# Feed-forward blocks that run on into each other, with the adaLN products of units 12 to 35 inside the gate products

## The diff under test

The loop over blocks and steps becomes one list of (block, tile); the down products of a tile always stand behind the gate and up products of the next item of that list, which may belong to the next block. The step of a block that holds only down products is left out, but for the last block. In blocks 1 to 8 of the first feed-forward, one adaLN unit rides in each of the steps 1, 2 and 3: its two halves take a bank of the down products' ring each, and each of their 8 matmuls stands behind one matmul of a gate product. VectorE adds the bias for each half by itself (48 small steps instead of 8 pairs).

```diff
-    for b in range(NBLK):
...
-        for step in range(ntt + 1):
...
-            if step < ntt:
-                o.put("gu", which, b, tiles[step], 0, bank=(rings["A"].next(), rings["A"].next()))
...
-                if step >= 1:
-                    o.put("dn", which, b, tiles[step - 1], m, bank=rings["DN"].next())
...
-        elif which == 0 and 12 + 3 * (b - 1) < 36:
-            us = range(12 + 3 * (b - 1), 15 + 3 * (b - 1))
-            bank = rings["C"].next()
-            ada_order(o, us, bank)
-            o.put("adaev", us[0], 3, bank=bank)
...
+    items = [(b, step) for b in range(NBLK) for step in range(ntt)]
+    prev = None
+    for cur in items + [None]:
+        b, step = cur if cur else (NBLK, 0)
...
+        riders = []
+        if which == 0 and 0 < b < 9 and 1 <= step <= 3:
+            riders = [(12 + 3 * (b - 1) + step - 1, bb) for bb in range(2)]
+
+        def gate_up(jj):
+            gu = ("gu", which, b, tiles[step], jj)
+            if riders:
+                o.rider[gu] = ("adap",) + riders[jj]
+            o.put(*gu, bank=(rings["A"].next(), rings["A"].next()))
+            if riders:
+                o.put(*o.rider[gu], bank=rings["DN"].next())
+                if jj == 1:
+                    o.give_back("ada", riders[jj][0])
...
+        for m in range(8):
+            if m == 4 and cur:
+                gate_up(1)
+                pump(2)
+            if prev:
+                o.put("dn", which, prev[0], tiles[prev[1]], m, bank=rings["DN"].next())
...
+        if cur and step == ntt - 1:
+            o.give_back("ffg", which, b)
+            o.give_back("ffu", which, b)
...
+        if prev and prev[1] == ntt - 1:
+            o.give_back("ffd", which, prev[0])
...
-            def dense(b, w, cs, t, i, done):
+            def dense(b, w, cs, t, i, done, rider=None):
                 n = TT_ALL[t][1]
                 for kc in range(8):
                     q.wait_ge(*MOD_AT[i, kc])
                     mm = e.matmul(bank_ap(b)[:, 0:n], lhsT=w[:, kc, cs], rhs=xnview(kc, t),
                                   start=kc == 0, stop=kc == 7)
+                    if rider:
+                        _kind, u, bb = rider
+                        if kc == 0:
+                            take_bank(BANK[rider], sig["mod"], ADA_AT[u, bb])
+                            unit_landed(q, ("ada", u))
+                        am = e.matmul(bank_ap(BANK[rider])[:, 0:2],
+                                      lhsT=unit_view(("ada", u))[:, kc, bb * 128:(bb + 1) * 128],
+                                      rhs=CONDB[:, kc, :], start=kc == 0, stop=kc == 7)
+                        if kc == 7:
+                            am.then_inc(sig["adap"], 1)
                 mm.then_inc(done, 1)
...
+            def adap(u, bb):
+                k = 2 * u + bb
+                q.wait_ge(sig["ld_bada"], 16)
+                q.wait_ge(sig["adap"], after("adap", u, bb))
+                e.tensor_scalar(out=MODT[:, k, :], in0=bank_ap(BANK["adap", u, bb])[:, 0:2],
+                                scalar1=BADA[:, k:k + 1], scalar2=None, op0=ALU.add).then_inc(sig["mod"], 1)
```

More of the change, by code:

```diff
@@ L151, in __init__ @@
         self.bank = {}
+        self.rider = {}
         self.wseq = self.weight_sequence()
@@ L269, in ff_order @@
     ntt = len(tiles)
-    for b in range(NBLK):
-        first = b == 0 and which == 0
-        last = b == NBLK - 1
-        for step in range(ntt + 1):
-            while side and side[0][0] <= step and not last:
-                pump(1)
-            if step < ntt:
-                o.put("gu", which, b, tiles[step], 0, bank=(rings["A"].next(), rings["A"].next()))
[L278 to L281, removed]
-                    bank = rings["C"].next()
[L283 to L289, removed]
-                if step >= 1:
-                    o.put("dn", which, b, tiles[step - 1], m, bank=rings["DN"].next())
[L292 to L305, removed]
-        elif which == 0 and 12 + 3 * (b - 1) < 36:
-            us = range(12 + 3 * (b - 1), 15 + 3 * (b - 1))
-            bank = rings["C"].next()
-            ada_order(o, us, bank)
-            o.put("adaev", us[0], 3, bank=bank)
-        if which == 0 and b == 9:
-            for i in range(3, 9):
-                o.put("der", i)
@@ new lines, in ff_order @@
+    items = [(b, step) for b in range(NBLK) for step in range(ntt)]
+    prev = None
+    for cur in items + [None]:
+        b, step = cur if cur else (NBLK, 0)
+        first, last = which == 0 and b == 0, b >= NBLK - 1
+        while side and side[0][0] <= step and not last:
+            pump(1)
+        riders = []
[10 more added lines that the diff above has]
+                    o.give_back("ada", riders[jj][0])
+        if cur:
+            gate_up(0)
+            pump(3)
+            if first and step + 1 < ntt:
+                run_all(norm_order(o, NORMS[step + 1], rings["B"]))
+            if first and step == 1:
+                bank = rings["C"].next()
+                ada_order(o, range(8, 12), bank)
+                o.put("adaev", 8, 4, bank=bank)
+                o.put("der", 2)
+        for m in range(8):
[4 more added lines that the diff above has]
+                o.put("dn", which, prev[0], tiles[prev[1]], m, bank=rings["DN"].next())
+                if which == 1 and prev[0] == NBLK - 1:
+                    o.put("out", tiles[prev[1]], m)
+                pump(3 if last else 2)
+        if cur and step == ntt - 1:
+            o.give_back("ffg", which, b)
+            o.give_back("ffu", which, b)
+        if prev and which == 0 and prev[0] == NBLK - 1:
+            t = tiles[prev[1]]
+            if t < 4:
+                o.put("spill", t)
+            side.append((prev[1], norm_order(o, NORMS[5 + t], rings["B"], gap=4)))
+        if prev and prev[1] == ntt - 1:
+            o.give_back("ffd", which, prev[0])
+            if which == 0 and prev[0] == 0:
+                o.put("mixconst")
+            if which == 0 and prev[0] == 9:
+                for i in range(3, 9):
+                    o.put("der", i)
+        prev = cur
@@ L529 @@
     "sq_a sq_p sq_v stat ln rstd sc_v sc_p xn_a xn_v "
-    "ada mod der gate up sil hb dn y "
+    "ada adap mod der gate up sil hb dn y "
     "qk qsq qst qln qrs qn kcast v vst vb "
@@ L687, in xnview @@
             return XN[:, c, t0:t0 + n]
-        SQ_AT, SC_AT, MOD_AT, PS_AT = {}, {}, {}, {}
+        SQ_AT, SC_AT, MOD_AT, PS_AT, ADA_AT = {}, {}, {}, {}, {}
         cnt = Count()
@@ L703, in build_program @@
                 PS_AT[st] = cnt.add("ps")
+            elif st[0] == "adaev":
+                k = cnt.add("ada")
+                for u in range(st[1], st[1] + st[2]):
+                    ADA_AT[u, 1] = k
+            elif st[0] == "adap":
+                ADA_AT[st[1:]] = cnt.add("ada")
         ADA_GROUPS = [st[1:] for st in o.steps if st[0] == "adaev"]
@@ L734, in unit_done @@
             if tag[0] == "ada":
-                return sig["ada"], after("ada", tag[1])
+                if tag[1] < 12:
+                    return sig["ada"], after("ada", tag[1])
+                return sig["adap"], after("adap", tag[1], 1)
             if tag[0] in ("ffg", "ffu"):
@@ L822, in ada @@
                 if u == group:
-                    take_bank(b, sig["mod"], after("adaev", group, units))
+                    take_bank(b, sig["mod"], ADA_AT[u, 1])
                 q.wait_ge(sig["condb"], 1)
@@ L850, in gu @@
                 unit_landed(q, ("ffg", which, b))
-                dense(bg, unit_view(("ffg", which, b)), cs, t, norm_of(2 * which, t), sig["gate"])
+                dense(bg, unit_view(("ffg", which, b)), cs, t, norm_of(2 * which, t), sig["gate"],
+                      o.rider.get(("gu", which, b, t, jj)))
                 take_bank(bu, sig["hb"], k)
@@ L1238, in adaev @@
                 ev.then_inc(sig["mod"], 1)
+            def adap(u, bb):
[4 more added lines that the diff above has]
+                                scalar1=BADA[:, k:k + 1], scalar2=None, op0=ALU.add).then_inc(sig["mod"], 1)
             def der(i):
                 src = MODT[:, i * 8:(i + 1) * 8, :]
-                q.wait_ge(sig["mod"], next(after("adaev", g, n) for g, n in ADA_GROUPS if g <= 4 * i + 3 < g + n))
+                q.wait_ge(sig["mod"], ADA_AT[4 * i + 3, 1])
                 if i % 3 == 0:
@@ L1471, in wo @@
                                        op0=ALU.mult, op1=ALU.add).then_inc(sig["wo"], 1)
-            do = dict(sq=sq, sc=sc, mod=mod, adaev=adaev, der=der, gu=gu, dn=dn, mixconst=mixconst, qkn=qkn,
+            do = dict(sq=sq, sc=sc, mod=mod, adaev=adaev, adap=adap, der=der, gu=gu, dn=dn, mixconst=mixconst, qkn=qkn,
                       vones=vones, v=v, ppad=ppad, phalo=phalo, p=p, psum=psum, pedge=pedge, pdiff=pdiff, cpv=cpv,
```

## The computation

```python
mod = silu(cond) @ w_ada + b_ada          # 9 x 1024 numbers: shift, scale, gate of three stages
h = rms_norm(x) * (1 + sc1) + sh1
a, u = split(h @ w_ff1_in)                # 2 x 2816 columns
x = x + 0.5 * g1 * ((silu(a) * u) @ w_ff1_out)
h = rms_norm(x) * (1 + sc2) + sh2
...                                       # pool mixer, attention, gated merge
x = x + g2 * (merged @ w_out)
h = rms_norm(x) * (1 + sc3) + sh3
x = x + 0.5 * g3 * swiglu2(h)             # a second feed-forward like the first
```

## Where the time went without the edit

| what | value |
|---|---|
| median of 3 runs | 1683.85 us (1682.64 to 1684.1) |
| the profiled execution's own time | 1680.3 us |
| its span on the slowest core | 1678.4 us |
| TensorE busy | 1517.8 us, 90% |
| VectorE busy | 948.3 us, 57% |
| ScalarE busy | 493.0 us, 29% |
| GpSimd busy | 159.1 us, 9% |
| granted TensorE clock, mean of the slowest core | 0.962 |
| chain that ended last, share of TensorE | 79% |

### One profiled run, no edit

How to read it: one execution, slowest core, us unless ns; L and a number is a source line. 1 busy time by engine, 2 the same in 40 slices (tenths; PEclk the granted TensorE clock), 3 DMA queues, 4 the chain that set the end, 5 groups by cost and what they waited for, 6 DMA issues and landing times.

```text
span 1678.4 us, 25279 instructions; the slowest of 8 cores (1673.0 to 1678.4 us)
## 1 busy us (share of the span) xinstructions
PE 1517.8 (90%) x8548; PEld 693.4 (41%) x8548; DVE 948.3 (57%) x1646; ACT 493.0 (29%) x739; POOL 159.1 (9%) x235
## 2 busy tenths in 40 slices
PE   1679999999999996688888998999999999999998
PEld 1234444444444442233444444444334444444443
DVE  2256566555675565455546564455466666666666
ACT  2551111101111016665746566044421011111110
POOL 2231000000000013300000000021200000000000
PEclk9889999999999998799999899999999999999999
DMA  9905432344323422347325265574222222222005
GB/s 176 246 10 92 76 55 41 56 76 76 53 41 58 76 70 109 88 88 170 66 58 136 86 139 128 121 170 76 51 38 38 38 38 38 38 39 38 13 1 201
DMA packets 35786, 134.68 MB, mean 80 GB/s; under 512 B 5072, under 2 KB 5200, under 8 KB 33616
## 3 DMA queue, kind: packets, MB, share of 16 engines
q0 software_dynamic: 22560, 79.88, 29.3%
q1 hardware_dynamic: 13104, 53.18, 9.4%
HBM read 191.95 MB, written 20.97 MB: 127 GB/s over the span
## 4 chain that ended last, share of the span: by engine, by line
PE 79%; DVE 6%; DMA 5%; issue 4%; ACT 4%; POOL 1%; DVEq 0%; ACTq 0%; POOLq 0%; SPq 0%
PE ps L815 48%; PE ps L864 18%; PE ps L1053 3%; DMA arena<-wts 3%; PE ps L1042 3%; DVE arena L1271 3%; PE ps L896 2%; PE ps L842 1%; ACT arena L1097 1%; PE ps L988 1%; PE ps L1011 1%; DMA arena<-xin 1%; DVE arena L1215 1%; POOL arena L1503 1%; DMA arena<-ebias 1%
## 5 line engine op out<-in xcount | busy, mean ns | idle before, releaser
L815 PE MATMUL ps<-arena 128*128 128x512 bf16 (+1 forms) x4096 | 919.2, 378 | 24.5 <-DMA arena<-wts 6.9
L815 PEld LDWEIGHTS ps<-arena 128*128 128x128 bf16 x4096 | 403.7, 100 | 485.8 <-issue 71.5
L1271 DVE SCALAR_TENSOR_TENSOR arena<-ps,arena 128x512 f32<-128x512 f32 (+1 forms) x792 | 512.6, 713 | 6.5 <-PE ps L864 6.1
L864 PE MATMUL ps<-arena 128*128 128x512 bf16 (+1 forms) x1584 | 381.2, 370 | 42.0 <-DVE arena L1271 23.7
L1108 ACT ACTIVATE arena<-ps 128x512 f32<-128x512 f32 (+1 forms) x198 | 113.5, 574 | 861.4 <-PE ps L815 861.3
L1263 DVE TENSOR_TENSOR arena<-arena,ps 128x512 bf16<-128x512 f32 (+1 forms) x198 | 130.3, 658 | 413.8 <-PE ps L815 386.9
L864 PEld LDWEIGHTS ps<-arena 128*128 128x128 bf16 x1584 | 144.0, 98 | 250.1 <-issue 114.6
L1488 POOL DMA_DIRECT2D arena<-wts x150 | 80.3, 540 | 1234.6 <-PE ps L815 1003.4
L1097 ACT ACTIVATE arena<-arena 128x512 bf16<-128x512 f32 (+1 forms) x108 | 80.4, 776 | 43.2 <-DVE arena L1215 23.3
L1215 DVE TENSOR_TENSOR arena<-arena 128x512 f32<-128x512 f32 (+1 forms) x92 | 60.9, 683 | 52.3 <-ACT arena L1088 36.1
L1173 ACT ACTIVATE arena<-ps 128x1024 bf16<-128x1024 f32 (+2 forms) x96 | 76.6, 829 | 20.6 <-PE ps L988 20.4
(11 more groups left out here) (85 smaller groups left out, 655.6 us busy)
## 6 DMA issues: line engine op xcount, KB each, us to landing
arena<-wts POOLq DMA_DIRECT2D x150, 512.0 KB, 8.1
arena<-xin SPq DMA_DIRECT2D x8, 1024.0 KB, 13.4
xspill<-arena SPq DMA_DIRECT2D x4, 2048.0 KB, 6.7
arena<-xspill SPq DMA_DIRECT2D x4, 2048.0 KB, 15.3
yoT<-arena SPq DMA_DIRECT2D x32, 256.0 KB, 2.1
arena<-ebias SPq DMA_DIRECT2D x12, 640.0 KB, 4.7
arena<-ebias SPq DMA_DIRECT2D x8, 768.0 KB, 4.9
nkT<-arena SPq DMA_DIRECT2D x8, 256.0 KB, 2.5
```

The costliest lines, as they stand in the source:

```text
L815: mm = e.matmul(bank_ap(b)[:, 0:n], lhsT=w[:, kc, cs], rhs=xnview(kc, t), start=kc == 0, stop=kc == 7)
L864: mm = e.matmul(bank_ap(bk)[:, 0:n], lhsT=w[:, jj, m * 128:(m + 1) * 128], rhs=HB[:, HB_TURN[which, b, t] % 2, jj, 0:n], start=jj == 0, st ...
L1271: e.scalar_tensor_tensor(out=xview(m, t), in0=bank_ap(BANK["dn", which, b, t, m])[:, 0:n], scalar=DER[:, 6 * which + 2, m, cond:cond + 1], ...
```

## Expected

TensorE was taken to bound both feed-forward phases, losing time at block boundaries. Savings of 37 + 4 + 16 + 12 less 15 for small products made 54 us, predicting 1630 us, range 1616 to 1652.

## On the chip

The edit saved 2.8% of the run time.

The changed kernel takes 1636.08 us at the median, the kernel before 1683.24 us beside it: a ratio of 0.9721, with a 95% interval of 0.9703 to 0.9738. The 1630 us forecast were 6 us too low, inside the range of 1616 to 1652. The ratio leaves out one of its four executions, at 1746.74 us, in which four cores ran at a lower granted clock (0.88 to 0.90). The span of the profiled execution (1636.12 us) on its slowest core is 1634.6 us.

What follows compares the result with a forecast made beforehand.

Steps and rivals of the forecast that it cites:

- The second feed-forward: Block boundaries of the second feed-forward: 24 down products take 6.81 us instead of 5.18; ten boundaries at 1.63 give 16 us.
- The eight inner boundaries of the first feed-forward: Boundaries with adaLN products, first feed-forward: 4.63 us waiting for VectorE's adds and 1.28 us adaLN products go, 37 us.
- The clock's 12 us: First feed-forward: granted clock averages 0.97 of 495 us, 15 us lost; 12 us expected back.
- The cost of the small products: 384 small products inside first feed-forward gate products: 40 ns each, pushing back the next dense product's weights, 15 us lost.
- The rival in which each shows two weight loads: Each small product shows its own and next dense weight load, 73 us; clock does not recover; 1700 us; slower 0.03.
- the step that failed: First feed-forward: granted clock is 0.50 for a while after some boundaries' gaps; without such gaps, 12 us come back.
- The two boundaries without adaLN: First feed-forward's two boundaries without adaLN: about 2 us each, so 4 gained; nothing counted for late weights.

## Afterwards

### Why the total was right and one of its reasons wrong

The kernel fell from 1683 to 1636 us because TensorE no longer stands still at the block boundaries of the two feed-forwards (on core 2, 31.0 us less over the eight boundaries with adaLN products and 16.2 us less in the second feed-forward), and because its granted clock no longer falls at the row of 48 adaLN products that ended a block of the first (10.9 of the 31.0 us). With blocks that run on, the fall took a pair: the wait for a PSUM bank just before the row, and the row just behind it.

**The second feed-forward: right.** The forecast took 1.63 us per boundary from starts, although the timeline of before shows no idle time there, and so 16 us over ten. From its first to its last down product the phase took 469.3 us before and 453.1 after, 16.2 us less. A block of 192 products now takes 41.44 us, 0.216 each.

**The eight inner boundaries of the first feed-forward: right in kind, a little too large.** The forecast was 37 us of waits and rows, less 15 us for small products between dense ones, plus 12 us of clock, 34 in all. In the kernel before, 419.1 us pass from a mark in block 1 (the start of the down products with which tile 3 ends, 181.77, core 2) to the same mark in block 9 (600.91): eight blocks, each with a row.

```profile
181.77 2.64 PE L864 MATMUL ps<-arena 128*128 128x512 bf16 x12
...
445.03 2.63 PE L864 MATMUL ps<-arena 128*128 128x512 bf16 x12
...
496.25 2.64 PE L864 MATMUL ps<-arena 128*128 128x512 bf16 x12
...
547.07 2.64 PE L864 MATMUL ps<-arena 128*128 128x512 bf16 x12
...
600.91 2.11 PE L864 MATMUL ps<-arena 128*128 128x512 bf16 x10
```

After (core 2), a block with small products takes 48.51 us (483.25 to 531.76, two starts of the halo's down products), and one without takes 46.67 (531.76 to 578.43):

```profile
483.25 1.04 PE L898 MATMUL ps<-arena 128*128 128x256 bf16 x8
...
531.76 1.04 PE L898 MATMUL ps<-arena 128*128 128x256 bf16 x8
...
578.43 1.04 PE L898 MATMUL ps<-arena 128*128 128x256 bf16 x8
```

Eight of the former make 388.1 us, 31.0 less. The dense and down products need 8 x 46.65 = 373.2 us in both. Before, the rest of 45.9 us is eight rows (9.8 us at 1.23), the waits and the clock. Two blocks with no fall of the clock took 51.22 and 50.82 us (445.03 to 496.25 to 547.07); the first has the row's longer wait, 1.29 us, the second the shorter, 0.90, and the two waits alternate. Four of each make 408.2 us, so that rows and waits are 35.0 us, and the other 10.9 are the clock. The forecast of 37 had taken its 4.63 us from a boundary with the longer wait; the mean of the two kinds is 4.4. The clock's 12 us were nearly right.

**The cost of the small products: right in sum, by luck.** At 40 ns each they were to cost 15 us, and eight blocks pay 14.9 us for them (1.86 each, 48.51 less 46.65). But one added 0.025 us, 9.8 us for 384, as much as in a row of its own (25 to 27 ns): the next dense product's weight load is not pushed back. The rival in which each shows two weight loads, 0.19 us, is ruled out by the same starts. The Trainium skill's page "TensorE: Matmul & The Clock Gate" states, in its section "Wait — 56ns, not 53.3ns?", that starts never come closer than about 25 ns however small the product; this trace agrees, with 25 to 27 ns. The other 5.1 us were not foreseen: the small products wait for their banks, 0.52 us at the first of a block and 0.06 us at two later ones, by the starts.

**Why the clock fell: the step that failed.** The forecast put the fall down to the gaps of the boundary, and let running on bring the clock back. It doesn't. With blocks that run on and the row left as a row at the end of its block, the kernel took 1657 us (before 1681): the row waited 1.35 to 1.78 us for its bank, the clock fell at all eight boundaries of core 2 (at seven or eight on every core), 1.5 to 1.7 us each, and from 190 to 560 us it was 0.96. With riders (the adaLN products inside gate products) and blocks that end as before, every gap between down products was there, the clock was 1.00, and the kernel took 1662 us. The gain of the riders is then the wait for the bank and the clock, not a cheaper product. A wait of that length alone doesn't do it: with riders and eight waits of about 1.75 us put in, the clock was 1.00 and the kernel took 1647 us against 1636, only the waits themselves. A row alone doesn't either: with blocks that run on and the row behind the first gate and up products of the next step, where its bank was free, the clock was 1.00 and the kernel took 1630 us (0.9706 of before, interval 0.9689 to 0.9722; the change itself 0.9721, 0.9703 to 0.9738). So the riders are one way to part the wait from the row, and another place of the row is at least as good: a block took 47.88 us there and 48.51 with riders.

The pair is not the only thing that the clock fell at. In the changed kernel TensorE waits for weights at the first boundary, with no row behind: on four cores for 3.1 to 3.5 us, and the clock fell; on the other four for 1.5 to 1.8 us, and it did not. And in the kernel before, the clock was down 0.4 us ahead of a row that began at 345.72 us (core 2; the number behind POOL's busy time is the granted clock):

```profile
344.00:345.30 1.30, 0.41 (x3) 0.13 (x2) 1.30 (x4) 0.00 (x0) 0.33 (x1) 1.00 1.12 221
345.30:345.70 0.40, 0.00 (x0) 0.01 (x1) 0.17 (x1) 0.00 (x0) 0.20 (x1) 0.51 0.75 113
```

There the gaps between the down products and the wait for the bank had come first, so the gaps that the forecast blamed may have had a part in it. Whether a wait as long as the wait and the row together, 2.6 to 3.0 us, would do it without a row was not run: that the products are tiny is not shown to matter by itself. The trace of before could have warned: its two boundaries without a row, with the same waits between the down products, were not followed by a slow clock (48 products in 10.36 us), and of the eight with a row five were on core 2 (three to five on every core).

In numbers, running on alone gave 24.4 us and riders alone 18.9, 43.3 together; the change gave 47.2. The difference of 3.9 us is within the three intervals (about 4, 5 and 3 us to either side).

**The two boundaries without adaLN: sign wrong at the first.** The forecast gave 4 us for both and counted nothing for weights. At the first, block 1's up weights are issued only when block 0's last gate product is done. Before, 2.1 us of waits and 3.5 us of down products stood between, and the weights came in time. After, TensorE was there first: on four cores 3.1 to 3.5 us of wait, then 8 products in 2.9 to 3.3 us instead of 1.73; on the other four 1.5 to 1.8 us of wait alone. From 133.10 to the first product of the next step (core 2) pass 15.75 us; the products there need 10.37, so 5.4 us are lost, where before 2.1 were. With only that boundary ended as before, the stretch was 3.0 us shorter on core 0; the total (0.9707 of before, interval 0.9676 to 0.9737) is too close to show it.

So the terms are: forecast 37 + 4 + 16 + 12 - 15 = 54; measured on core 2, 35.0 + 10.9 - 14.9 = 31.0 over the eight inner boundaries, 16.2 in the second feed-forward, and 2.8 given back in the rest of the first (28.2 in all there): 3.3 us lost at the first boundary and 0.5 gained elsewhere. What the second boundary without adaLN gave by itself was not parted from that. The part between the phases cost 0.4 us more, so that core 2's last down product came 44.0 us earlier; the profiled executions differ by 44.2 us (1680.3 and 1636.12), the medians by 47.2.

### What to carry to other kernels

Read the pace from starts: a stretch whose idle column is empty can still lose a quarter of its time (1.63 of 6.81 us here) when modelled ends overlap, and running the next block's products into such a stretch gave all of it back here, where the slower engine, VectorE, was busy for 259 of 400 us after the change. Ask what waits just before a run of tiny products, and give the run a bank that has long been free, by a change of place or by spreading it, before spending code on interleaving. When a gap is closed, see what had been landing in it: the transfer that it had covered can be the new wait.

### What the runs showed of the hardware that was not expected

With blocks that run on, a wait of 1.35 to 1.78 us followed by 1.2 us of products of 2 columns was followed by a slow clock at eight of eight boundaries of core 2, and at seven or eight on every core; the same row without the wait, and a wait of 1.75 us without the row, at none on any core (1.00 from 190 to 560 us). A wait for weights alone was followed by it on the four cores where it lasted 3.1 to 3.5 us, and not on the four where it lasted 1.5 to 1.8 us. The slow clock was the lower of the two levels, 1.2 GHz: a granted clock of 0.50, and products of 512 columns started 0.43 us apart instead of 0.216 (by their weight loads, at 349.09 and 349.52 us in the kernel before).

A product of 2 columns with weights of its own, set between two of 512 columns, adds 0.025 us, as much as one in a row of its kind.
